# Four wide weight slots of 4 MB, the last expert in quarters, and the combination's first half ahead of the gate product

**Profile.** How to read it: one execution, slowest core, us unless ns; L and a number is a source line. 1 busy time by engine, 2 the same in 40 slices (tenths; PEclk the granted TensorE clock), 3 DMA queues, 4 the chain that set the end, 5 groups by cost and what they waited for, 6 DMA issues and landing times.

```text
span 1377.0 us, 15476 instructions
## 1 busy us (share of the span) xinstructions
PE 1237.3 (90%) x5850; PEld 655.0 (48%) x5850; DVE 481.6 (35%) x831; ACT 264.2 (19%) x483; POOL 70.1 (5%) x77
## 2 busy tenths in 40 slices
PE   6898989799999999989988998989898989899886
PEld 6787977588876333333333333333333333333332
DVE  6574633545643222232222332222232222332225
ACT  4517343443423000000000000000000000000002
POOL 3202000000000000000000000000000000000000
PEclk9887999899999999999999999999999999999997
DMA  6411462165375899999999999999999999999992
GB/s 227 134 61 62 91 142 74 61 244 202 142 329 242 361 429 428 428 427 429 429 428 428 429 429 428 429 428 429 427 429 429 428 427 429 429 428 428 428 430 109
DMA packets 62953, 454.26 MB, mean 330 GB/s; under 512 B 5547, under 2 KB 26316, under 8 KB 37708
## 3 DMA queue, kind: packets, MB, share of 16 engines
q1 hardware_dynamic: 61772, 452.88, 80.5%
q10 hardware_dynamic: 1152, 0.98, 0.2%
HBM read 451.35 MB, written 2.49 MB: 330 GB/s over the span
## 4 chain that ended last, share of the span: by engine, by line
DMA 45%; PE 44%; DVE 4%; ACT 3%; issue 2%; SPq 1%; DVEq 0%; ACTq 0%
DMA ring_mem<-in_w_up 42%; PE psum L1546 18%; PE psum L1274 6%; PE psum L1569 2%; PE psum L1439 2%; PE psum L1441 2%; PE psum L1440 2%; PE psum L1314 2%; PE psum L1421 2%; PE psum L1547 1%; DMA arena<-bias_skew 1%; DMA ring_mem<-in_w_in 1%; PE psum L1509 1%; SPq L381 1%; ACT ring_mem L604 1%
## 5 line engine op out<-in xcount | busy, mean ns | idle before, releaser
L1546 PE MATMUL psum<-ring_mem,arena 128*64 128x512 f32 x1008 | 462.2, 613 | 62.0 <-DMA ring_mem<-in_w_up 62.0
L1547 PE MATMUL psum<-ring_mem,arena 128*64 128x512 f32 x1008 | 463.3, 615 | 0.0
L1546 PEld LDWEIGHTS psum<-ring_mem,arena 128*64 128x64 f32 x1008 | 138.8, 141 | 357.3 <-issue 357.2
L1569 PE MATMUL psum<-ring_mem,arena 128*64 128x512 f32 x1024 | 239.4, 622 | 0.5 <-issue 0.5
L1191 DVE SCALAR_TENSOR_TENSOR arena<-psum,arena 64x512 f32<-64x512 f32 x32 | 24.2, 757 | 484.7 <-ACT arena L733 484.5
L1198 DVE TENSOR_TENSOR arena<-psum,arena 128x512 f32<-128x512 f32 x256 | 156.0, 682 | 1.9 <-PE psum L1582 0.9
L1569 PEld LDWEIGHTS psum<-ring_mem,arena 128*64 128x64 f32 x1024 | 73.7, 143 | 150.4 <-issue 150.4
L1547 PEld LDWEIGHTS psum<-ring_mem,arena 128*64 128x64 f32 x1008 | 138.8, 141 | 0.0
L1274 PE MATMUL psum<-arena,ring_mem 128*128 128x256 f32 x512 | 116.4, 389 | 2.3 <-DMA ring_mem<-in_w_in 2.3
L733 ACT ACTIVATE arena<-psum,arena 64x512 f32<-64x512 f32 x32 | 21.9, 685 | 484.7 <-PE psum L1547 484.7
L1274 PEld LDWEIGHTS psum<-arena,ring_mem 128*128 128x128 f32 x512 | 99.8, 196 | 16.9 <-DMA ring_mem<-in_w_in 2.5
(11 more groups left out here) (320 smaller groups left out, 1021.5 us busy)
## 6 DMA issues: line engine op xcount, KB each, us to landing
ring_mem<-in_w_down SPq DMA_DIRECT2D x64, 2048.0 KB, 18.1
ring_mem<-in_w_gate SPq DMA_DIRECT2D x63, 2048.0 KB, 16.1
ring_mem<-in_w_up SPq DMA_DIRECT2D x63, 2048.0 KB, 20.5
ring_mem<-in_w_in SPq DMA_DIRECT2D x9, 2048.0 KB, 9.5
ring_mem<-in_w_out SPq DMA_DIRECT2D x8, 2048.0 KB, 7.9
arena<-in_x SPq DMA_DIRECT2D x4, 1024.0 KB, 6.1
ring_mem<-in_w_glu SPq DMA_DIRECT2D x2, 2048.0 KB, 7.7
arena<-bias_skew SPq DMA_DIRECT2D x8, 256.0 KB, 14.4
```

Source lines behind the costliest of these rows:

```text
L1546: g = mm(psum[0:64, 0, :], rows[:, 8 * half + c, :], wg[:, c, :], start=st, stop=sp_)
L1547: u = mm(psum[64:128, 0, :], rows[:, 8 * half + c, :], wu[:, c, :], start=st, stop=sp_)
L1569: last = mm(psum[64 * (n % 2):64 * (n % 2) + 64, 2 + n // 2, :], hid[:, 2 * half + c, :], w[:, c, 512 * n:512 * n + 512], start=(half == 0 ...
```

**Starting point.**

- time, median of 3: 1374.57 us (1374.5 to 1377.64)
- profiled execution, its own time: 1378.85 us
- its span: 1377.0 us
- PE / DVE / ACT / POOL busy: 90% / 35% / 19% / 5%
- DMA queue of the weights: 452.88 MB, 80.5% of 16 engines' span
- mean rate over the span: 330 GB/s
- granted TensorE clock, mean: 0.948
- chain that ended last: DMA 45%, PE 44%, DVE 4%, ACT 3%

**Task.**

```python
# D_MODEL 2048, D_FF_EXPERT 512, 4 groups x 8 experts, 256 tokens
for g in range(N_EXPERT_GROUPS):
    gate = jnp.einsum('td,edf->tef', t, w_gate[g])
    up = jnp.einsum('td,edf->tef', t, w_up[g])
    wgt = (expert_w * group_mask[:, g:g + 1])[..., None]
    hid = (jax.nn.silu(gate) * up).astype(f32) * wgt
    out = out + jnp.einsum('tef,efd->td', hid.astype(t.dtype), w_down[g])
...
x = x + hierarchical_moe(rmsnorm(x, g_norm_ffn), ...)
return rmsnorm(x, g_final)
```

**Modification.** The expert weights get four slots of 4 MB, `wide`, in place of six of 2 MB and two side slots. Gate, up and down of an expert are one transfer each, and transfer 3e+t goes to slot (3e+t) mod 4. Gate waits for the down product two experts back (`rows_mm`); up and down wait for the gate and up product of the previous expert (`gu_done`). The first expert comes as two halves of gate and up and one down, the last as four quarters of gate and up and two column halves of down. TensorE does the first combination after 12 of 16 inner chunks, three products of the second ahead of the turn and one behind it; down is done one column half after the other. VectorE adds the first 128 tokens' rows ahead of the product of gate and up. Around the first expert, VectorE reads the scales later and in two parts, and fewer filler products run. After the last expert the combination goes by column halves over six banks, the square root's table is loaded ahead, and GpSimd and ScalarE compute the first half of the output. The final gain is fetched later.

```diff
-        side = [view(M0 + SLOT * k, [SLOT]) for k in range(2)]
+        wide = [view(2 * SLOT * k, [2 * SLOT]) for k in range(WIDE)]
...
+        def slot_of(r, t):
+            return (3 * r + t) % WIDE
...
+            def fetch_expert(m, r, i=0, first=0):
+                e = 4 * m + r
+                sp.wait_ge(rows_mm, 8 * i + (2 * e - 2))
+                fetch(GATE, slot_of(r, GATE), 4 * i, e)
+                sp.wait_ge(gu_done, 4 * i + e)
+                fetch(UP, slot_of(r, UP), 4 * i, e)
+                fetch(DOWN, slot_of(r, DOWN), 4 * i, e)
...
+            fetch_rows(0, 0, 0, 0, 8, wide_landed[0])
             sp.wait_ge(consumed, NPRE - 1)
+            fetch_rows(1, 0, 0, 8, 8, wide_landed[1])
             sp.wait_ge(consumed, NPRE)
+            fetch(DOWN, 2, 0)
             sp.wait_ge(gather_mm, DC)
+            fetch(GATE, slot_of(1, GATE), 1)
+            sp.wait_ge(half_done, 1)
+            fetch(UP, slot_of(1, UP), 1)
+            sp.wait_ge(gu_done, 1)
+            fetch(DOWN, slot_of(1, DOWN), 1)
+            fetch_expert(0, 2)
+            sp.wait_ge(routed, 1)
+            for h in range(2):
+                sp.dma_start(g_fin[h], a["g_final"][1024 * h:1024 * h + 1024].partition_broadcast(P)).then_inc(gfin_in, 16)
+            fetch_expert(0, 3)
+            with sp.Fori(0, NE // 4 - 2) as i:
+                for r in range(4):
+                    fetch_expert(1, r, i)
...
+            sp.wait_ge(rows_mm, 2 * LAST - 2)
+            for q in range(2):
+                fetch_rows(slot_of(3, GATE), SLOT * q, LAST, 4 * q, 4, late_landed[GATE] if q % 2 else wide_landed[slot_of(3, GATE)])
+            sp.wait_ge(gu_done, LAST)
+            for q in range(2, 4):
+                fetch_rows(slot_of(3, UP), SLOT * (q - 2), LAST, 4 * q, 4, late_landed[UP] if q % 2 else wide_landed[slot_of(3, UP)])
+            for h in range(2):
+                slot = slot_of(3, DOWN)
+                sp.dma_start(wide[slot][:, SLOT * h:SLOT * h + SLOT].rearrange("p (c n) -> p c n", c=4), down_of(LAST, 1024 * h, 1024)
+                             ).then_inc(late_landed[DOWN] if h else wide_landed[slot], 16)
...
# ScalarE, after the last expert
+            nc_s.activation(stat[:, 26:27], half_pi[:, :], ACT.Sqrt).then_inc(fin_root, 1)
+            for i, (h, b, g) in enumerate(LAST_ROWS):
+                n = 2 * h + g
+                sc.wait_ge(summed, 8 * nx + (8 * NE + i + 1))
+                if i >= 2:
+                    sc.wait_ge(fin_sq, i - 1)
+                nc_s.activation(squares_fin[:, i % 2, :], x1[:, b, 512 * n:512 * n + 512], ACT.Square, accum_out=tok_sq[:, b, n:n + 1]).then_inc(fin_sq, 1)
...
# VectorE, around the first expert and in the loop
-            v.wait_ge(scales_mm, 1)
-            nv.tensor_copy(row_scales[:, :, :], psum[:, 2, 0:2 * NE * XM].rearrange("p (m n) -> p m n", n=2 * NE)).then_inc(scales_out, 1)
...
+            v.wait_ge(scales_mm, 1)
+            nv.tensor_copy(row_scales[:, 0, :], psum[:, 2, 0:2 * NE]).then_inc(scales_out, 1)
...
             with v.Fori(1, NE) as e:
+                add_rows(e - 1, 0)
                 gate(e, scale_at[64:128, bass.ds(e + NE, 1)])
-                add_rows(e - 1)
+                add_rows(e - 1, 1)
                 places_and_rows(e, row_of[:, bass.ds(e, 1)])
...
# TensorE
-            keep_busy(6)
+            keep_busy(4)
...
-            keep_busy(3)
+            keep_busy(2)
...
+            def down_half(slot_rows, h):
+                for c in range(4):
+                    for g in range(2):
+                        last = mm(psum[64 * g:64 * g + 64, 2 + h, :], hid[:, c, :], slot_rows[:, c, 512 * g:512 * g + 512],
+                                  start=(c == 0), stop=(c == 3))
+                last.then_inc(rows_mm, 1)
...
+            def hidden(block_no, prev):
+                combine(prev, 1, range(3))
                 turn(block_no)
+                combine(prev, 1, range(3, 4))
+
+            def expert(block_no, prev, slots, landed_at):
+                pe.wait_ge(hs_ready, block_no)
+                wg, wu = (as_rows(wide[slots[t]], DC) for t in (GATE, UP))
+                for t in (GATE, UP):
+                    pe.wait_ge(wide_landed[slots[t]], landed_at[t])
+                gate_up(range(12), wg, wu, hs)
+                combine_first(prev)
+                gate_up(range(12, DC), wg[:, 12:, :], wu[:, 12:, :], hs).then_inc(gu_done, 1)
+                hidden(block_no, prev)
+                pe.wait_ge(wide_landed[slots[DOWN]], landed_at[DOWN])
+                down(block_no, slots[DOWN])
```

More of the change, by code:

```diff
@@ L29 @@
 RING, SLOT = 6, 4096
-PRE = 2
+PRE, WIDE = 2, 4
 N_WIN, N_GLU, N_OUT = 9, 2, 8
@@ L173, in hymba_block @@
         hid = view(R2 + 1536, [4, CAP])
-        g_fin = view(M0 + 2560, [D])
+        squares_fin = view(M0 + 8192, [2, 512])
         result = view(0, [TB, D])
@@ L205, in hymba_block @@
         landed = [sem(f"ring{k}_landed") for k in range(RING)]
-        consumed, side_landed = sem("ring_consumed"), [sem("side0_landed"), sem("side1_landed")]
+        consumed, wide_landed = sem("ring_consumed"), [sem(f"wide{k}_landed") for k in range(WIDE)]
+        half_done, gu_done, rows_mm = sem("half_done"), sem("gu_done"), sem("rows_mm")
+        late_landed = [sem(name) for name in ("late_gate", "late_up", "late_down")]
         x_in, x_again = [sem("x_in0"), sem("x_in1")], sem("x_again")
@@ L310, in slot3, with arrivals, chunks_of, down_of @@
             return ring[k].rearrange("p (c n) -> p c n", c=chunks)
[L312 to L323, removed]
+        GATE, UP, DOWN = range(3)
+        LAST = NE - 1
+        def slot_of(r, t):
+            return (3 * r + t) % WIDE
+        def arrivals(m, r, t):
+            slot, visit = slot_of(r, t), (3 * r + t) // WIDE
+            return 48 * m + (16 * visit + 16 + 16 * (slot < 2))
+        EXTRA = (400, 416, 400)
+        LAST_ROWS = [(h, b, g) for h in range(2) for b in range(TB) for g in range(2)]
+        LAST_BANKS = (4, 5, 6, 7, 0, 1, 4, 5)
+        def chunks_of(name, e, c0, n, first=0):
+            return a[name].rearrange("e (p c) f -> e p c f", p=P)[first:, :, c0:c0 + n, :][bass.ds(e, 1)]
+        def down_of(e, c0, n, first=0):
+            return a["w_down"].rearrange("e (p c) d -> e p c d", p=P)[first:, :, :, c0:c0 + n][bass.ds(e, 1)]
         @block.sync
@@ L377, in _, with fetch @@
                 n += 1
[L379 to L385, removed]
+            def fetch(t, slot, e, first=0):
+                if t == DOWN:
+                    src = down_of(e, 0, D, first)
+                else:
+                    src = chunks_of(("w_gate", "w_up")[t], e, 0, DC, first)
+                sp.dma_start(wide[slot].rearrange("p (c n) -> p c n", c=4 if t == DOWN else DC), src).then_inc(wide_landed[slot], 16)
@@ L399, in _ @@
[L399 to L409, removed]
@@ new lines, in _ @@
+            fetch_expert(0, 3)
+            with sp.Fori(0, NE // 4 - 2) as i:
+                for r in range(4):
+                    fetch_expert(1, r, i)
+            for r in range(3):
+                fetch_expert(NE // 4 - 1, r)
+            sp.wait_ge(rows_mm, 2 * LAST - 2)
[4 more added lines that the diff above has]
+                fetch_rows(slot_of(3, UP), SLOT * (q - 2), LAST, 4 * q, 4, late_landed[UP] if q % 2 else wide_landed[slot_of(3, UP)])
@@ L416, in _ @@
                     e = sp.value_load(xexp_i[0:1, bass.ds(j, 1)], min_val=0, max_val=NE - 1)
-                    for k in range(RING):
-                        refill(e, j + NE, k)
+                    sp.wait_ge(gu_done, j + NE)
+                    fetch(GATE, GATE, e)
+                    fetch(UP, UP, e)
+                    sp.wait_ge(rows_mm, 2 * j + 2 * NE)
+                    fetch(DOWN, DOWN, e)
             for b in range(TB):
-                for h in range(2):
-                    sp.wait_ge(fin_ready, 2 * b + h + 1)
-                    cols = slice(1024 * h, 1024 * h + 1024)
+                for done, cols in ((fin_first, slice(0, 1024)), (fin_ready, slice(1024, D))):
+                    sp.wait_ge(done, b + 1)
                     sp.dma_start(out[P * b:P * (b + 1), cols], result[:, b, cols]).then_inc(stored, 16)
@@ L498, in _ @@
                     base = pool.value_load(xbase_i[0:1, bass.ds(j, 1)], min_val=0, max_val=SLOTS)
-                    pool.wait_ge(consumed, RING * j + (NPRE + 4 + RING * (NE - 1)))
+                    pool.wait_ge(gu_done, j + NE)
                     window(base)
+            pool.wait_ge(gfin_in, 32)
+            for b in range(TB):
+                pool.wait_ge(summed, 8 * nx + (8 * NE + 2 * b + 2))
+                pool.tensor_tensor(result[:, b, 0:1024], x1[:, b, 0:1024], g_fin[0], ALU.mult).then_inc(gained, 1)
         @block.scalar
@@ L756, in _ @@
                     hidden_and_rows(j + NE)
-            for b in range(TB):
[L758 to L762, removed]
-                sc.wait_ge(fin_rt, b + 1)
```

(161 more changed lines are left out.)

31 lines of the change are left out of this document (15 added, 16 removed).

**After the run.** The kernel now needs 1.7% more time.

| | before | after |
|---|---|---|
| median | 1375.14 us (4 runs) | 1400.59 us (4 runs, 1399.52 to 1407.73) |
| ratio after / before | | 1.0171, 95% interval 1.0129 to 1.0214 |
| profiled execution, its own time / its span | 1378.85 / 1377.0 us | 1399.52 / 1397.7 us |
| PE busy | 90% | 87% |
| granted TensorE clock, mean | 0.948 | 0.942 |

A forecast was written before the change was run, and what follows sets the result against it. Between 500 and 1300 us transfers set the pace (DMA share 1.01 at 428 GB/s, TensorE 89% busy). From 1374.6 us, 12 off at the end, 3 off at the start, 5 added for the stream: 1365 us, range 1353 to 1386.

The forecast's parts named there:

- 12 us at the end: Last expert and output: smaller parts, down product about 8 us earlier, about 4 us more behind it, together 12 us off.
- 3 at the start: First expert: hidden rows about 4 us earlier, 1.5 us of filler gone, 2.4 us for the final gain; 3 us off.
- the price of that coupling: Weight stream: up and down requested only after the whole gate and up product; 5 us allowed over thirty experts.
- the loop through a dry queue: Each expert's cycle: landing, issue and wake, products and combination take 28.1 us, below 29.4; 29.8 with a slowed clock.
- the landing: Weight stream: 4 MB take 12 us from issue to landing on a dry queue.
- The wait for up's weights: TensorE in each expert: waits in one stretch of 2 to 3.7 us.
- The halved clock: TensorE after its wait: clock may fall to 0.50, worth 1.7 us, making the loop 29.8 us.
- The combination inside the product: Gate and up product: four combination products inside it add 1.9 us before the next request.
- The prediction's rival: Stream: clock falls in every expert, landings later, 31 experts each 0.9 us more, 28 us, ending at 1388; slower 0.21.
- The last 4 of 16 chunks: Last gate and up product: only these wait for the last landing, 1.7 us at full clock.
- The first column half's combination: After the last expert: the first half is combined while the second is multiplied; part of about 4 us more.
- The next dry spell: Transfer queue near 470 us, 0.19 share: ends earlier, but 2.4 us of final gain no longer hides in it.

**Why the prediction was wrong.**

The prediction said 1365 us, a gain of 10, from 12 us at the end, 3 at the start and a loss of 5 in the stream. Measured were 1400.6 us against 1375.1. In the two profiled executions, 20.7 us apart, the three terms are 2.3 us at the end, about 2.5 at the start and a loss of 25.5 in the stream.

**The main cause: the new slots release too late, and the weight stream runs dry.** The next expert's up and down weights may only be requested when the whole gate and up product is done, with four combination products inside it. The stream fell from 428 to 417 GB/s between 480 and 1300 us, the mean cycle from one expert to the next rose from 29.4 to 30.35 us, and the data of the last expert ended 23.0 us later (1369.4 us against 1346.4), although the stream had a lead of about 2.5 us at the start: 25.5 us lost. Two runs show that it is the moment of the request. With the four combination products moved behind the gate and up product, which is then done 1.3 us earlier (13.9 us at full clock instead of 15.2), the rate is 429 GB/s and the time 0.9958 of the kernel before; with the first 2 MB of up's weights requested at half of the product it is 431 GB/s and 0.9951. TensorE's granted clock was 0.96 in both and 0.95 in the changed kernel. Splitting each 4 MB in two under the same waits gave 1.0106 and 421 GB/s, no different from the changed kernel as it is on another chip (1.0128, interval 1.0071 to 1.0185, and 421 GB/s), so size is not the cause.

**The step that failed is the price of that coupling**, which the prediction had found, with its mechanism, and had sized at "a gap of about 0.4 in some experts", 5 us in all. It took the loop through a dry queue as the cycle: 12 us from request to landing, 0.5 of issue and wake, 13.7 of products and 1.9 of combination, 28.1 us at full clock and 29.8 with 1.7 for a halved one. The term that was too small is the landing: 12 us holds only when nothing stands in the queue ahead of up's weights. It took 15.2 us in the cycle whose wait was 5.18 us, since weights requested earlier were still moving, and 13.6 in the mean. With a mean product of 16.6 us that makes the 30.35. (Why it took 13.4 us even at 741.83 us, where the queue ran dry around the request, isn't shown.) The two cases do not cancel: a request to a dry queue at full clock gives a cycle of 27.5 us, a request behind other transfers, followed by a halved clock, one of 33.6, and the cycles swung between 27.5 and 35.0 us. The other terms held in the main or were too large. The wait for up's weights was 3.5 us in the mean, as forecast (2 to 3.7), though up to 7.7. The halved clock cost 1.7 us in most of the products that it hit, as forecast, and about 3 in five of 28. The combination inside the product cost 1.3 us, not 1.9. The prediction's rival, in which every expert takes 0.9 us more and the kernel 1388 us, had the right size for the stream (measured 0.98 over 28 experts); it ended too low mainly because the 12 us of the end were counted as safe.

**The end was mis-sized: 2.3 us, not 12.** From the last byte of weights to the end of the kernel it takes 28.3 us instead of 30.6. The last expert's finer pieces landed in time, but TensorE was no longer waiting for them: it went from the down product of the expert before straight into the last gate and up product at 1356.1 us and reached the last down product at 1374.3, 4.9 us after the data had ended (before 6.3). So 1.4 us were won where 8 had been expected. (The last 4 of 16 chunks, put at 1.7 us, take a quarter of 13.7, which is 3.4; in the trace they took 3.7.) Behind the down product about 4 us were expected and 0.9 won: from there to the end it takes 16.4 us instead of 17.3. The first column half's combination was taken to overlap with the second half's product, but in the code it comes behind both halves. The load of the square root's table did leave the chain, but ScalarE now squares all eight pieces one after another (1384.1 to 1389.0 us) before any output is scaled, and the first output starts 8.3 us behind the down product, where it was 8.4 before.

**The start was about right.** The down product of the first expert starts 4.4 us earlier, as forecast (about 4), and ends 6.5 us earlier. The next dry spell ends 5.2 us earlier; less 2.4 us for the 1 MB of the final gain, which now stands inside the stream, that leaves 2.8 us of the 3 predicted. By the bytes still to come at 480 us, 370.2 MB instead of 371.2, the lead is 2.4. The filler products, booked at 1.5 us, are not the reason: with fewer of them the clock was 0.78 in the window from 410 to 414 us, where it had been 1.00, and the first weights of expert 1 were requested only 0.35 us earlier.

**The clock's part in the loss stays open.** The products show that half clock delayed releases, by 1.7 to 3 us. With 2.84 us of filler products behind each down product the clock was at full speed from 598 us on and the kernel took 1.0074 of the time before (1.0023 to 1.0125): well above the two cures, and not clear of the changed kernel's 1.0128. So a full clock alone does not cure it, and what it is worth alone isn't shown. The Trainium skill (TensorE: Matmul & The Clock Gate, HAM oscillation — how this bites in real kernels) describes a matmul loop whose waits for data make the engine start each tile at the low clock, again and again. The trace agrees in the long cycles: 0.50 from 634 to 640 us behind a wait of 5.18 us. It does not happen in every cycle here, since a wait of 2.08 us at 603.8 us was followed by products at full speed.

**VectorE's new order was part of the change that the prediction booked nothing for.** With it alone put back the kernel takes 1423.6 us against 1399.0 for the changed one on the same chip, since TensorE then waits 2.51 us for the added rows in each expert and runs part of the down product at half clock. This isn't a gain over the kernel before, in which the combination stood behind the turn: the early addition is what lets TensorE combine ahead of the turn without that wait. With either of the two cures above the kernel is 0.4 to 0.5% below the one before, about what the two ends (4.8 us, 0.35%) are worth.

**What to carry to other kernels.**

Where transfers set the pace, compare two moments in each cycle: when the queue holds its last byte, and when the slot for the next request comes free at the slowest that its consumer can run, halved clock included. Take the time from request to landing with what stands ahead in the queue, not only the time through an empty one. Moving a release ahead of unrelated work, or splitting one refill so that half of it is requested early, cost nothing that could be measured and brought about 2% here. And expect nothing from a better tail until you have checked that the engine is waiting for the last data, and not behind it.

**What the runs showed of the hardware.**

- Whether a wait of TensorE halves its clock is not settled by the wait's length alone. In the changed kernel, between 480 and 1340 us, each of the 10 waits for weights of 2.0 to 2.8 us was followed by full clock and each of the 19 of 3.15 us or more by 0.50. In the kernel before, each wait of 2.7 us was followed by 0.50. With the three filler products a wait of 2.65 us was followed by full clock and one of 1.94 us by 0.50.
- It makes no difference what the wait is for: with VectorE's order put back, TensorE waited 2.51 us for VectorE in every expert, and 0.50 followed each time, with the turn and part of the down product slowed (8.74 us instead of 7.09). After 5.18 us the half clock lasted some 7 us.
- On a dry queue 4 MB took 12.1 us from issue to landing (652.67 us), 2.3 us more than the 9.8 that the bytes take at 428 GB/s. The Trainium skill (SBUF — State Buffer, The DMA setup-cost knee) puts a roughly fixed 2 us on each transfer, whatever its size; the trace agrees. While the queue stays full this cost doesn't show: 2 MB pieces ran at 428 GB/s and 4 MB ones, mixed with some of 2 MB, at 431.
